# Attention steps of a hybrid encoder layer placed at other points of a matmul stream

## What was changed

The list of ticks is changed: fp32 steps of different heads now share a tick (of the transposes, products with values, fp32 logits and the query transposes), 18 groups in all. The two halves of a head's B transposes go to banks 6 and 4 in one tick instead of through bank 6 in two; C does the same. Transposed outputs of B and C use bank 5. The bias additions of B heads three and four go from the T_3B stage and the first T_MK tick to T_MK + 9 and T_MK + 13. The low key parts of B heads one and two go from VectorE to GpSimd, one tick earlier. ScalarE's queue also issues two reads of 32 x 64 bytes near the start, with a stride of 64 KB in the weights and in x.

```diff
-A_T_AT = [T_3B + 3 + 2 * j for j in range(PAIRS - 1)] + [T_MK + 2]
+A_T_AT = [T_3B + 3 + 2 * j for j in range(PAIRS - 1)] + [T_MK + 3]
-A_V_AT = [T_3B + 6 + 4 * g for g in range(GOES - 1)] + [T_MK + 4]
+A_V_AT = [T_3B + 7 + 4 * g for g in range(GOES - 1)] + [T_MK + 6]
-B_T_AT = [[t + 3, t + 4] for t in B_L_AT]
-B_V_AT = [t + 6 for t in B_L_AT]
-B_Y_AT = [t + 8 for t in B_L_AT]
-C_L_AT = [T_MK + 24, T_MK + 26]
-C_T_AT = [T_MK + 28, T_MK + 30]
+B_T_AT = [T_MK + 6] + [t + 3 for t in B_L_AT[1:]]
+C_L_AT, C_T_AT = T_MK + 23, T_MK + 30
 C_V_AT = [T_OUT + 2, T_OUT + 6]
-C_Y_AT = [T_OUT + 4, T_OUT + 8]
+C_G_AT = [t + 1 for t in C_V_AT]
+C_Y_AT = [T_OUT + 6, T_OUT + 10]
+B_V_AT = B_T_AT[1:] + [C_T_AT]
+B_G_AT = [t + 1 for t in B_V_AT]
+B_Y_AT = B_V_AT[1:] + [C_V_AT[0]]
+C_M_AT, C_E_AT = [C_L_AT + 2, C_L_AT + 3], [C_L_AT + 3, C_L_AT + 4]
+C_L_BANK, C_T_BANK = (0, 1), (6, 4)
-CHOSEN_AT, BIAS_AT = T_3B + 3, [T_3B + 9, T_3B + 10, T_3B + 12, T_MK]
+CHOSEN_AT, BIAS_AT = T_3B + 3, [T_3B + 9, T_3B + 12, T_MK + 9, T_MK + 13]
-BK_SPLIT_AT = [T_3B + 8, T_3B + 12, T_MK + 4, T_MK + 13]
+BK_SPLIT_AT = [T_3B + 8, T_3B + 12, T_MK + 9, T_MK + 13]
-BQ_AT, CQ_AT = T_3B + 2, T_MK + 8
+BQ_AT, CQ_AT = T_3B + 3, T_MK + 6
+AHEAD, AHEAD_STEP = 32, 16384
...
+                for h in range(2):
+                    if n == BK_SPLIT_AT[h] + 1:
+                        pool.wait_ge(s.bk_high, h + 1)
+                        pool.tensor_tensor(chunks(bk_lo[:, h, :], 2), chunks(bkT[:, h, :], 2), bk_hi[h].bitcast(F32), ALU.subtract)\
+                            .then_inc(s.bk_low_first, 1)
...
-                if n - 2 in BK_SPLIT_AT:
+                if n - 2 in BK_SPLIT_AT[2:]:
...
+            for i, src in enumerate((w_stream, xT)):
+                ahead = src[0:AHEAD * AHEAD_STEP].rearrange("(p w) -> p w", p=AHEAD)[:, 0:16]
+                act.dma_start(touched[0:AHEAD, 16 * i:16 * i + 16], ahead).then_inc(s.ahead, 16)
...
-                    for i in range(2):
-                        if n == B_T_AT[h][i]:
...
+                    if n == B_T_AT[h]:
+                        pe.wait_ge(s.b_probs, h + 1)
...
+                        for i, b in enumerate((6, 4)):
+                            turn(bank[b], [SB[:, h % 2, P * t:P * t + P] for t in range(4 * i, 4 * i + 4)], s.b_turned)
```

More of the change, by code:

```diff
@@ L290, in __init__ @@
         self.bk_high = sem("bk_high")
+        self.bk_low_first = sem("bk_low_first")
         self.bk_low = sem("bk_low")
@@ L362, in __init__ @@
         self.x_second = sem("x_second")
+        self.ahead = sem("ahead")
         self.w_first = sem("w_first")
@@ L506, in hybrid_layer @@
         fin = small("fin", 5)
+        touched = small("touched", 32)
         pace, warm = small("pace", 1), small("warm", 2)
@@ L737, in y_high @@
                     act.wait_ge(s.y_low, PAIRS)
-                act.activation(yT_hi[m // 8][:, m % 8, :], bank[7][:, 256 + P * (m % 2):256 + P * (m % 2) + P], ACT.Copy)\
+                act.activation(yT_hi[m // 8][:, m % 8, :], bank[5][:, P * (m % 2):P * (m % 2) + P], ACT.Copy)\
                    .then_inc(s.y_high, 1)
@@ L816, in _ @@
                 if n == T_IQ - 4:
+                    act.wait_ge(s.ahead, 32)
                     act.activation(warm[:, 1:2], ident[:, 0:1], ACT.Sqrt)
@@ L945, in _ @@
                 for h in range(BH):
-                    if n == B_T_AT[h][0]:
+                    if n == B_T_AT[h]:
                         act.wait_ge(s.b_turned, 2 * h + 1)
@@ L950, in _ @@
                         act.activation(PTB[:, h % 2, 0:512], bank[6], ACT.Copy).then_inc(s.b_copied, 1)
-                for c in range(2):
-                    if n == C_T_AT[c]:
+                if n == C_T_AT:
+                    act.wait_ge(s.a_out, GOES)
+                    for c in range(2):
                         act.wait_ge(s.c_turned, c + 1)
-                        act.wait_ge(s.a_out, GOES)
-                        act.activation(PT[:, c, :], bank[6], ACT.Copy).then_inc(s.c_copied, 1)
+                        act.activation(PT[:, c, :], bank[C_T_BANK[c]], ACT.Copy).then_inc(s.c_copied, 1)
                 for j in range(PAIRS):
@@ L968, in _ @@
                 for c in range(2):
-                    if n == C_L_AT[c]:
+                    if n == C_E_AT[c]:
                         act.wait_ge(s.c_neg, c + 1)
@@ L973, in _ @@
                             i = AH + BH + 2 * c + e
-                            last = act.activation(SA[:, c, e, 0:NMEM], bank[4 + c][:, NMEM * e:NMEM * e + NMEM], ACT.Exp,
+                            last = act.activation(SA[:, c, e, 0:NMEM], bank[C_L_BANK[c]][:, NMEM * e:NMEM * e + NMEM], ACT.Exp,
                                                   bias=neg[:, i:i + 1], accum_out=den[:, i:i + 1])
@@ L1197, in y_low @@
                     dve.wait_ge(s.tbm_ready, BH)
-                dve.tensor_tensor(yT_lo[m // 8][:, m % 8, :], bank[7][:, 256 + P * (m % 2):256 + P * (m % 2) + P],
+                dve.tensor_tensor(yT_lo[m // 8][:, m % 8, :], bank[5][:, P * (m % 2):P * (m % 2) + P],
                                   yT_hi[m // 8][:, m % 8, :].bitcast(F32), ALU.subtract).then_inc(s.y_low, 1)
@@ L1245, in _ @@
                         y_low(8 + h, 9 + h)
+                for c in range(2):
+                    if n == C_G_AT[c]:
+                        i = AH + BH + 2 * c
+                        dve.wait_ge(s.c_probs, c + 1)
+                        dve.reciprocal(rec[:, i:i + 2], den[:, i:i + 2]).then_inc(s.c_rec, 1)
+                        y_free(13 + 2 * c)
+                        dve.wait_ge(s.c_out, c + 1)
+                        dve.wait_ge(s.c_rec, c + 1)
+                        carry()
+                        for e in range(2):
+                            gated(12 + 2 * c + e, slice(0, P), bank[7][:, P * e:P * e + P], i + e, True)
                 if n + NW - 1 < TICKS and not by_pool(n + NW - 1):
@@ L1262, in _ @@
                     dve.wait_ge(s.q_turned, 4)
-                    dve.tensor_copy(cqT[:, :, :].rearrange("p a b -> p (a b)"), bank[6]).then_inc(s.cqT_ready, 1)
+                    dve.tensor_copy(cqT[:, :, :].rearrange("p a b -> p (a b)"), bank[5]).then_inc(s.cqT_ready, 1)
                 if n in (T_MV - 1, T_MV):
@@ L1284, in _ @@
                 for h in range(BH):
-                    if n == B_V_AT[h]:
+                    if n == B_G_AT[h]:
                         i = AH + h
@@ L1295, in _ @@
                         gated(8 + h, slice(0, P), bank[7][:, 0:P], i, True)
[L1296 to L1306, removed]
                 for h in range(BH):
-                    if n == B_T_AT[h][1]:
+                    if n == B_T_AT[h] + 1:
                         dve.wait_ge(s.b_turned, 2 * h + 2)
-                        dve.tensor_copy(PTB[:, h % 2, 512:1024], bank[6]).then_inc(s.b_copied2, 1)
+                        if h >= 2:
+                            dve.wait_ge(s.b_out, h - 1)
+                        dve.tensor_copy(PTB[:, h % 2, 512:1024], bank[4]).then_inc(s.b_copied2, 1)
                 for j in range(PAIRS):
@@ L1334, in _ @@
                 for c in range(2):
-                    if n == C_L_AT[c]:
+                    if n == C_M_AT[c]:
                         i = AH + BH + 2 * c
                         dve.wait_ge(s.c_logits, c + 1)
-                        dve.tensor_reduce(mx[:, i:i + 2], chunks(bank[4 + c], 2), AX.X, ALU.max).then_inc(s.c_smax, 1)
+                        dve.tensor_reduce(mx[:, i:i + 2], chunks(bank[C_L_BANK[c]], 2), AX.X, ALU.max).then_inc(s.c_smax, 1)
                         negated(i, 2, s.c_smax, c + 1, s.c_neg)
@@ L1593, in y_turn @@
                 for i in range(m, m + count):
-                    last = pe.transpose(bank[7][:, 256 + P * (i % 2):384 + P * (i % 2)], y[:, i % 2, :], ident[:, :])
+                    last = pe.transpose(bank[5][:, P * (i % 2):P * (i % 2) + P], y[:, i % 2, :], ident[:, :])
                 last.then_inc(s.y_turned, count)
@@ L1607, in attention @@
                     if n == B_Y_AT[h]:
+                        pe.wait_ge(s.b_smax, min(h + 3, BH))
+                        if h >= 1:
+                            pe.wait_ge(s.y_low, PAIRS + h)
                         y_turn(8 + h)
@@ L1610, in attention @@
                     if n == C_Y_AT[c]:
+                        pe.wait_ge(s.y_low, 12 + 2 * c)
                         y_turn(12 + 2 * c, 2)
@@ L1634, in attention @@
                             pe.wait_ge(s.ya_made, GOES)
-                        else:
-                            pe.wait_ge(s.y_low, PAIRS + h)
-                        if h == 0:
                             pe.wait_ge(s.bv_evA, 4)
@@ L1647, in attention @@
                         pe.wait_ge(s.mv_ready, 2)
-                        pe.wait_ge(s.y_low, 12 + 2 * c)
                         for e in range(2):
@@ L1654, in attention @@
                 if n == CQ_AT:
-                    pe.wait_ge(s.b_copied2, 1)
```

(31 more changed lines are left out.)

## What the kernel has to compute

```python
def reference(x, mem, g_norm, w_in, sinks, rel_bias, g_mem, w_mem_kv, w_out, g_final):
    h = x                                        # (1, 1024, 2048) float32, one layer
    proj = rms_norm(h, g_norm) @ w_in
    (aq, ak, av, bq, bk, bv, iq, ik, iw, cq, gate) = split(proj)
    oa = sliding_window_sink_attention(aq, ak, av, sinks, rel_bias)      # 16 heads of 64, window 128
    ob = indexed_sparse_attention(bq, bk, bv, iq, ik, iw, rel_bias)      # 4 heads of 128, top 256 of 1024 keys
    mk, mv = split(rms_norm(mem, g_mem) @ w_mem_kv)                      # 256 memory rows
    oc = memory_cross_attention(cq, mk, mv)                              # 4 heads of 128
    y = concatenate([oa, ob, oc]) * silu(gate)
    return rms_norm(h + y @ w_out, g_final)
```

## Baseline

| what | value |
|---|---|
| median of 2 runs | 456.51 us (446.99 to 466.04) |
| the profiled execution, its time | 446.99 us |
| its span, slowest core (all: 442.3 to 445.2) | 445.2 us |
| PE busy | 433.3 us, 97% |
| VectorE busy | 339.8 us, 76% |
| ScalarE busy | 270.9 us, 61% |
| GpSimd busy | 98.5 us, 22% |

### Profiler output for the unedited kernel

How to read it: one execution, slowest core, us unless ns; L and a number is a source line. 1 busy time by engine, 2 the same in 40 slices (tenths; PEclk the granted TensorE clock), 3 DMA queues, 4 the chain that set the end, 5 groups by cost and what they waited for, 6 DMA issues and landing times.

```text
span 445.2 us, 6310 instructions; the slowest of 8 cores (442.3 to 445.2 us)
## 1 busy us (share of the span) xinstructions
PE 433.3 (97%) x2246; PEld 363.8 (82%) x2246; DVE 339.8 (76%) x617; ACT 270.9 (61%) x412; POOL 98.5 (22%) x53
## 2 busy tenths in 40 slices
PE   8999999999999999999999999999999999999992
PEld 7788888888898888888888888788789988888872
DVE  3989738164379999999999997467976565588994
ACT  5774738163377666666676677567763445677782
POOL 3000000003504565566566531020010000000000
PEclk9999999999999999999999999999999999999998
DMA  8896661634159999998699966986097527999912
GB/s 214 248 304 205 168 182 55 191 96 118 48 181 296 347 326 307 321 277 302 192 299 302 296 185 187 227 234 192 0 274 247 144 71 224 306 348 345 333 50 96
DMA packets 37067, 97.23 MB, mean 218 GB/s; under 512 B 4588, under 2 KB 7660, under 8 KB 37036
## 3 DMA queue, kind: packets, MB, share of 16 engines
q1 hardware_dynamic: 33068, 89.88, 65.2%
q10 hardware_dynamic: 3968, 6.95, 6.2%
HBM read 94.97 MB, written 1.58 MB: 217 GB/s over the span
## 4 chain that ended last, share of the span: by engine, by line
PE 83%; DVE 7%; DMA 4%; ACT 3%; issue 2%; SPq 1%; ACTq 0%; DVEq 0%
PE bank L1416 22%; PE bank L1420 22%; PE bank L1418 22%; PE bank L1497 3%; DVE w_lo L1045 3%; DMA w_raw<-w_stream 2%; PE bank L1588 2%; PE bank L1641 2%; PE bank L1543 2%; PE bank L1544 2%; PE bank L1545 2%; PE bank L1463 1%; DMA x_gained<-x_turned 1%; DVE memT_lo L1369 1%; ACT w_hi L715 1%
## 5 line engine op out<-in xcount | busy, mean ns | idle before, releaser
L715 ACT ACTIVATE w_hi<-w_raw 128x512 fp32r<-128x512 f32 (+2 forms) x116 | 93.3, 808 | 54.4 <-PE bank L1420 32.9
L1045 DVE TENSOR_TENSOR w_lo<-w_raw,w_hi 128x512 fp32r<-128x512 f32 (+2 forms) x96 | 86.3, 909 | 38.9 <-ACT w_hi L715 38.7
L1416 PE MATMUL bank<-w_hi,hn_hi 128*128 128x512 f32 (+2 forms) x304 | 104.6, 378 | 0.0
L1418 PE MATMUL bank<-w_lo,hn_hi 128*128 128x512 f32 (+2 forms) x304 | 102.9, 373 | 0.0
L1420 PE MATMUL bank<-w_hi,hn_lo 128*128 128x512 f32 (+2 forms) x304 | 102.9, 373 | 0.0
L1416 PEld LDWEIGHTS bank<-w_hi,hn_hi 128*128 128x128 f32 x304 | 57.0, 188 | 10.9 <-issue 0.4
L1420 PEld LDWEIGHTS bank<-w_hi,hn_lo 128*128 128x128 f32 x304 | 57.2, 188 | 10.2
L1418 PEld LDWEIGHTS bank<-w_lo,hn_hi 128*128 128x128 f32 x304 | 57.2, 188 | 9.8
L654 POOL TENSOR_TENSOR w_lo<-w_raw,w_hi 128x1024 fp32r<-128x1024 f32 (+1 forms) x20 | 47.1, 2356 | 58.4 <-DVE w_lo L1045 29.2
L1171 DVE MAX8 top<-W 128x8 f32<-128x1024 f32 x32 | 39.0, 1217 | 0.0
L1174 DVE MATCH_REPLACE8 W<-top,W 128x1024 f32<-128x1024 f32 x32 | 38.7, 1209 | 0.0
(11 more groups left out here) (237 smaller groups left out, 760.5 us busy)
## 6 DMA issues: line engine op xcount, KB each, us to landing
w_raw<-w_stream SPq DMA_DIRECT2D x50, 512.0 KB, 6.7
w_raw<-w_stream SPq DMA_DIRECT2D x63, 256.0 KB, 4.9
x_gained<-x_turned SPq DMA_DIRECT2D x14, 512.0 KB, 6.5
w_raw_own<-w_stream SPq DMA_DIRECT2D x12, 512.0 KB, 5.8
w_raw_out<-w_stream SPq DMA_DIRECT2D x12, 512.0 KB, 7.3
w_raw_mid<-w_stream SPq DMA_DIRECT2D x10, 512.0 KB, 6.9
w_raw_early<-w_stream SPq DMA_DIRECT2D x9, 512.0 KB, 8.0
w_raw_early<-w_stream SPq DMA_DIRECT2D x16, 256.0 KB, 5.5
```

Source lines behind the costliest of these rows:

```text
L715: act.activation(w_hi[:, n % NW, 0:w], raw, ACT.Copy).then_inc(s.w_high, 1)
L1045: dve.tensor_tensor(dst, raw, hi.bitcast(F32), ALU.subtract).then_inc(s.w_low_dve, 1)
L1416: pe.matmul(d, hi, r, start=start, stop=False, skip_group_check=mixed)
L1418: pe.matmul(d, hi, r, start=False, stop=False, skip_group_check=mixed)
```

## A guess before measuring

PE at the full granted clock was taken to bound every stage the change touches. 446.99 - 0.3 (switches) - 0.8 (waits) gave about 445.9 us; the forecast was 445.8 us, range 442.6 to 449.0.

## Measured

Slower: a run takes 0.55% more time than it did.

| kernel | median of its runs | ratio to before (interval) |
|---|---|---|
| before | 447.57 us (10 runs) | 1 |
| changed | 450.12 us (11 runs) | 1.0055 (1.0037 to 1.0074) |

The changed kernel is slower by a little over half a per cent, about 2.5 us, and the prediction had it 1 to 2 us faster.

The account below looks back on a forecast made before the run.

Parts of the forecast that it names:

- VectorE is rid of four operations there: PE's waits for the value rows (0.5 us) and the last A pair (0.4 us) should mostly go: 0.8 us gained.
- The bound: PE bounds every stage the change touches, busy in nine tenths or more of every slice between first and last.
- The grouping: About 17 fewer switches between fp32r and short fp32 groups on PE: worth 0 to 1.4 us, taken as 0.3.
- The rival: Tied steps: four B heads each 2.4 us late, PE still 9.6 us, about 456 us; slower by over 2%: chance 0.04.
- The early reads: The reads beside the first loads near the start: taken as nothing.
- The starting point: The time of the kernel before from which the gains were subtracted: 446.99 us.

## Review

### Why the prediction was wrong

**Main cause.** The low key part of B head two was put on GpSimd at a place where VectorE had work that PE was about to need. The GpSimd pass ran 2.58 us and held one memT_lo operation of VectorE (a low part of the memory rows) for 2.61 us instead of 0.48. Through the maximum and exp of an A pair and the evacuation of the values behind it, PE lost about 0.8 us in the last two ticks of the T_3B stage and 0.8 to 0.9 us more in the first tick of T_MK. The kernel before with nothing but the two parts of heads one and two moved to GpSimd took 450.03 us, 1.0046 of before (1.0031 to 1.0062); the changed kernel with nothing but the parts moved back to VectorE took 447.65 us, the time of before.

**The failed step: "VectorE is rid of four operations there".** The prediction subtracted 0.8 us because two waits of PE, 0.5 us for the value rows and 0.4 us for the last A pair, would mostly go: that pair's transposes come a tick later and VectorE has less to do. The second half of this reason failed. It counted operations taken from VectorE and not what the engine that took them over does to it. The wait for the value rows grew: the first tick of T_MK took 2.60 us in the median of the cores instead of 1.68. A new wait came for the A pair ahead of the last, 0.78 us in the last two ticks of T_3B. The first half was right: the last pair's transposes no longer wait, which gave 0.66 us (the second tick of T_MK took 3.93 us before, and its matmuls and transposes without a wait take 3.27). So the term came out as a loss of about 1.0 us instead of a gain of 0.8. With head two's pass moved to a later place, and VectorE's copy out of bank 4 put ahead of a weight part, the other two waits were gone as well: the last two ticks of T_3B took 7.32 us instead of 8.10, and the first tick of T_MK 1.43 us in six of eight cores. For the last two ticks of T_3B this is the doing of the pass in every core. The first tick of T_MK varies by itself, 1.43 to 2.20 us in the kernel before, and what makes it vary stays open.

**A term that was missing.** The prediction had no price for bank 4 being both the target of the second half of the transposes and of the next logits. In the changed kernel with the parts back on VectorE, moving that copy ahead of one w_lo operation brought 0.95 us in the tick before the logits of B head two (3.78 to 2.83 us), and 0.10 and 0.26 us before those of heads three and four. The kernel went from 447.65 to 446.76 us.

**The sum of it.** In the stages from T_3B up to the output, the medians of the cores give + 0.92 us (the first T_MK tick, with its own spread in it) and + 0.78 us by the second GpSimd pass, + 1.3 by bank 4, - 0.66 by the last A pair and - 0.5 for all the rest, together the 1.84 us by which the changed kernel is longer there.

**The bound was read rightly.** The prediction said that PE at full clock bounds the kernel all through. It does in all kernels at full clock, with the same main matmuls and, where nothing stalls and the same steps fall in a tick, the same time in each tick.

**The grouping was worth little, as foretold.** The prediction read from one group of transposes that leaving fp32r and coming back costs PE nearly nothing, and put 17 fewer switches at 0.3 us. In PE's rows from T_3B on, 35 stretches of plain fp32 matmuls became 17. What is left for them is the 0.5 us above and 0.16 us in the output stage. That is a remainder: no kernel undid the grouping alone, and other steps moved with it. The clearest single case shows nothing: in T_3B a group of four transposes and the products with the values were in two ticks of 4.17 and 3.18 us, and in two such ticks with the group joined they took 2.89 and 4.47, 7.35 and 7.36 in all.

**The rival had the right engine and the wrong path.** As its strongest way to a slower end the prediction had the tied steps of four B heads each wait 2.4 us for a GpSimd pass, 9.6 us in all, and about 456 us. PE did not wait for the results of a pass; head one's pass cost nothing (ticks 8 to 13 of T_3B take 21.41 us with it and without) and head two's cost through VectorE. The early reads were taken as nothing, and without them the changed kernel took 450.42 us, which is no difference.

**The starting point.** The prediction went out from a single execution of 446.99 us, near the fastest of ten with a median of 447.57. This puts 0.6 us of the distance to the measured time on the baseline and not on the change.

**What stays open.** The medians of the stages give 1.58 us between the changed kernel and the one with the parts back, the times 2.5. The interval of the ratio leaves room for it (1.0037 to 1.0074 against 0.9984 to 1.002). Single cores lost more than the median: the last tick but one of T_3B took 5.2 us in five cores of the changed kernel and 5.4, 5.5 and 6.4 in three. The stretch from the last tick to the end varied between 8.8 and 11.1 us among cores with no clear relation to the edits. How the remaining 0.9 us divides between the two is not known.

### What to carry to other kernels

Before work is moved from VectorE to GpSimd, list what VectorE runs at the same time. Here operations with two inputs in SBUF, and even a negation of 0.17 us, ended only with the pass in which they started, while others beside a pass were not held. So the pass belongs into a gap of VectorE, or beside work that nobody is close behind. The pass needs a semaphore that puts it there, as an idle GpSimd otherwise takes it as soon as its input exists. When a buffer gets a second use, look where the operation that frees it stands in its engine's order: here it stood behind one that itself waited for PE.

### What the runs showed of the hardware

The smallest operation was held longest by proportion: a negation of 128x2 took 2.36 us beside a GpSimd pass of 2.40 us, fourteen times its 0.17. It has only one input in SBUF. The Trainium skill ("SBUF — State Buffer", "Who interferes with whom") lists tensor_scalar among the operations that can take both ports where their operands meet the conditions, which fits this row.

Not every VectorE operation was held. In the kernel before with the two key parts on GpSimd, a pass ran from 296.71 to 299.10 us on core 0. The maximum of an A pair reads its logits from PSUM and one tile from SBUF, and took what it takes elsewhere; the negation behind it ended with the pass:

```profile
296.71 2.39 POOL L680 TENSOR_TENSOR bk_lo<-bkT,w_hi 128x1024 fp32r<-128x1024 f32 x1
297.08 0.48 DVE L1326 CUSTOM_DVE_ANT_0 SA<-bank,TA,sink 128x256 f32<-128x256 f32 x1
...
297.60 1.52 DVE L1198 TENSOR_SCALAR neg<-mx 128x2 f32<-128x2 f32 x1
```

MAX8 over a 128x1024 f32 tile, the choice of keys, takes 1.21 to 1.23 us in all its executions in the changed kernel, though nearly all of them lie beside GpSimd's passes over the weights.

Changing between fp32r matmuls and a short group of plain fp32 ones cost PE at most some hundredths of a us each time, if all of the 0.7 us that is left over is put down to the 18 stretches fewer.
